# Modulation sums by VectorE and a small product, and retention values by three products of high and low parts

## What was changed

1. **Modulation sums.** When `weigh` has finished a chunk, VectorE transposes its accumulator in blocks of 32 x 32 and sums over 32 columns (`row_sums`). `extra` now multiplies these sums by a constant matrix of ones at every 32nd place (`every`, 128 x 32, made once at the start), in four products that write 32 partitions each; `mod_sums` only adds the bias.
2. **Placing.** 10 chunks instead of 12 are weighed in the heads, 10 instead of 8 in the feed-forward, and the places of `weigh`, `extra` and `mod_sums` move with them.
3. **Retention values.** ScalarE rounds the scores (`PT_HI`) and the values (`VN_HI`) to high parts, VectorE takes the low parts (`PT_LO`, `VN_LO`), and `values` makes three fp32r products where there was one f32 product.

```diff
 EXTRA = [(0, n) for n in range(4, 12)] + [(1, n) for n in range(12)]
-EARLY = 12
+EARLY = 10
+EXTRA_AT = (2, 4, 6, 9, 11, 15, 16, 19)
...
+        def turned_sums(c):
+
+            return (at(3072, 1024) if c < EARLY else at(6144, 1024)), st[:, 32 + 32 * (c % 2):64 + 32 * (c % 2)]
...
+        PT_LO = sb("PT_LO", [P, 6, 256], F32R, arena_at)[:, :, :]
+        VN_HI = sb("VN_HI", [P, 4, 512], F32R, arena_at + 4 * 4096)[:, :, :]
+        PT_HI = [big_hi[:, 2048 * h:2048 * h + 1536].rearrange("p (a b) -> p a b", a=6) for h in range(RH)]
+        VN_LO = [big_lo[:, 2048 * h:2048 * (h + 1)].rearrange("p (a b) -> p a b", a=4) for h in range(RH)]
...
+                act.wait_ge(sem["sc_read"], h + 1)
+                if h == RH - 1:
+                    act.wait_ge(sem["ada_used"], 2 * EARLY - 1)
+                act.activation(PT_HI[h], PT, ACT.Copy).then_inc(sem["pt_high"], 1)
                 used(f"vb{h}")
-                act.activation(VN[:, :, :], ps[:, a:a + 4, :], ACT.Copy).then_inc(sem["v_read"], 1)
+                act.activation(VN_HI, ps[:, a:a + 4, :], ACT.Copy).then_inc(sem["v_read"], 1)
...
@@ -1300,6 +1316,7 @@
             stt = dve.scalar_tensor_tensor
             dve.memset(const[:, C_SZ:C_SZ + 256], 0.0).then_inc(sem["sz_set"], 1)
             dve.wait_ge(sem["cols_full"], 2)
+            dve.wait_ge(sem["ident_in"], 16)
...
+            dve.tensor_reduce(every[:, :], ident.rearrange("p (q n) -> p n q", q=4), AX.X, ALU.add)
...
-                m = mod[:, d, 4 * n:4 * n + 4, 0:r]
-                dve.tensor_reduce(m.rearrange("p j m -> p m j"), ps[:, b:b + r, :].rearrange("p m (j n) -> p m j n", j=4), AX.X, ALU.add)
-                drain()
-                op(m, m, bias, ALU.add).then_inc(sem["mod_ready"], 1)
+                sums = bank(b)[:, 0:4 * r].rearrange("p (m j) -> p j m", m=r)
+                op(mod[:, d, 4 * n:4 * n + 4, 0:r], sums, bias, ALU.add).then_inc(sem["mod_ready"], 1)
+
+            def row_sums(c):
+
+                assert s.count("extra") >= c - 1
+                r = len(rows_of(c))
+                turned, sums = turned_sums(c)
+                drain()
+                dve.transpose(turned[:, 0:512 * r], acc_of(c)[0][:, 0:r, :].rearrange("p m n -> p (m n)"))
+                drain()
+                dve.tensor_reduce(sums[:, 0:16 * r], turned[:, 0:512 * r].rearrange("p (g n) -> p g n", n=32), AX.X, ALU.add).then_inc(sem["row_sums"], 1)
+                drain()
...
-                    assert s.count("extra") >= (c - 1 if c < EARLY else c)
...
                     i.then_inc(sem["ada_used"], 1)
+                    if ks[-1] == KD - 1:
+                        row_sums(c)
...
+            def value_low(h):
+                drain()
+                dve.wait_ge(sem["v_read"], h + 1)
+                lo(VN_LO[h], ps[:, head_banks(h)[0]:head_banks(h)[0] + 4, :], VN_HI).then_inc(sem["v_low"], 1)
...
+                if h:
+                    value_low(h - 1)
                 weigh()
                 ahead(f"qa{h}")
-                weigh()
                 if h:
...
@@ -1486,11 +1520,6 @@
                 ahead(f"qb{h}")
                 if h:
                     on_lo(h - 1)
-                else:
-                    weigh()
...
                     mod_sums(b)
-                    ahead(f"g0{h}")
-                    weigh()
+                ahead(f"g0{h}")
+                weigh()
+                if h:
                     mod_sums(b + 2)
-                    weigh()
-                    ahead(f"g1{h}")
+                weigh()
+                ahead(f"g1{h}")
+                weigh()
+                if h != 1:
                     mod_sums(b)
-                else:
-                    mod_sums(b)
-                    ahead("g10")
...
-                weigh()
+                dve.wait_ge(sem["pt_high"], h + 1)
+                lo(PT_LO, PT, PT_HI[h])
...
+            value_low(3)
             ahead("o0")
...
                 up(i)
-                if i in (3, 6, 9, 12):
+                if i in EXTRA_AT:
                     mod_sums(4 if i % 2 else 6)
-                weigh(2 if i % 3 == 2 else 3)
+                weigh(4 if i in (4, 9) else 3)
...
             for i in range(15, 22):
                 up(i)
-                if i in (15, 19):
-                    mod_sums(4 if i % 2 else 6)
-                weigh((3, 3, 2, 0, 2, 2, 2)[i - 15])
+                if i in EXTRA_AT:
+                    mod_sums(4)
+                weigh(3)
             ahead("e0")
...
-            mod_sums(0)
+            weigh()
...
             ahead("e3")
+            mod_sums(4)
+            mod_sums(6)
...
             def extra(b):
 
                 c = s.next("extra") - 1
-                acc, done = acc_of(c)
-                pe.wait_ge(sem["ada_used"], done)
-                for m in rows_of(c):
-                    for j in range(4):
-                        i = turn(bank(b + m)[:, j * P:(j + 1) * P], acc[:, m, j * P:(j + 1) * P])
+                n = 4 * len(rows_of(c))
+                pe.wait_ge(sem["row_sums"], c + 1)
+                for q in range(4):
+                    i = pe.matmul(ps[32 * q:32 * q + 32, b, 0:n], every[:, :], turned_sums(c)[1][:, 0:4 * n].rearrange("p (g q) -> p g q", q=4)[:, :, q], start=True, stop=True)
                 i.then_inc(sem["at_full"], 1)
...
             def values(h):
                 a = head_banks(h)[0]
-                pe.wait_ge(sem["v_read"], h + 1)
-                pe.wait_ge(sem["sc_read"], h + 1)
+                pe.wait_ge(sem["v_low"], h + 1)
                 for t in range(4):
                     keys = [(0, 0), (1, 1), (2, 2), (3, 3)] if t < 2 else [(4, 2), (5, 3)]
                     for n, (m, j) in enumerate(keys):
-                        i = pe.matmul(bank(a + t), PT[:, m, (t % 2) * P:(t % 2 + 1) * P], VN[:, j, :], start=(n == 0), stop=(n == len(keys) - 1))
+                        c = slice((t % 2) * P, (t % 2 + 1) * P)
+                        pe.matmul(bank(a + t), PT_HI[h][:, m, c], VN_HI[:, j, :], start=(n == 0), stop=False)
+                        pe.matmul(bank(a + t), PT_LO[:, m, c], VN_HI[:, j, :], start=False, stop=False)
+                        i = pe.matmul(bank(a + t), PT_HI[h][:, m, c], VN_LO[h][:, j, :], start=False, stop=(n == len(keys) - 1))
                 i.then_inc(sem["rpv_full"], 1)
...
-                extra(b + 2)
+                if h:
+                    extra(b + 2)
...
-                extra(b)
+                if h != 1:
+                    extra(b)
...
-                        if t == 0 and cols_at:
-                            extra(cols_at)
...
-            up(2)
-            up(3)
-            extra(4)
-            for i in range(4, 14):
+            for i in range(2, 14):
                 up(i)
-                if i in (6, 9, 12):
+                if i in EXTRA_AT:
                     mod_read()
                     extra(4 if i % 2 else 6)
...
-                if i in (15, 19):
+                if i in EXTRA_AT:
                     pe.wait_ge(sem["xa_read"], 3)
                     mod_read()
-                    extra(4 if i % 2 else 6)
+                    extra(4)
...
-            strip(4, "e2", hid, 19, 3, (0,), False, False)
+            used(strip(4, "e2", hid, 19, 3, range(3), False, True))
             pe.wait_ge(sem["gm_ready"], 22)
-            extra(0)
-            used(strip(4, "e2", hid, 19, 3, (1, 2), False, True))
-            mod_read()
             used(strip(0, "e3", hid, 11, 4, range(4), True, False))
             pe.wait_ge(sem["xa_read"], 4)
-            last_strip("e4", 4, "e5", 3, hid, 15, None, True)
+            extra(4)
+            extra(6)
+            last_strip("e4", 4, "e5", 3, hid, 15, True)
```

More of the change, by code:

```diff
@@ L222, in build @@
         st = sb("st", [P, 176])
+        every = sb("every", [P, 32])
         ps = ctx.enter_context(nc.psum_tensor("ps", [P, 8, 512], F32))
@@ L229, in build @@
                  "rstd_ready", "on_hi", "on_lo", "ident_in", "sz_set", "cols_full", "cols_read", "c_in",
-                 "xt_full", "xt_read", "xm_ready", "h_part", "front_used", "xc_in", "ada_used", "row_ready", "at_full",
-                 "mod_ready", "qk_half", "qk_read", "g_read", "sc_full", "sc_read", "v_read",
+                 "xt_full", "xt_read", "xm_ready", "h_part", "front_used", "xc_in", "ada_used", "row_ready", "at_full", "row_sums",
+                 "mod_ready", "qk_half", "qk_read", "g_read", "sc_full", "sc_read", "v_read", "v_low", "pt_high",
                  "rpv_full", "on_ready", "ot_full", "ot_mul", "xa_read", "x0_ready",
@@ L568, in _ @@
             for c in range(EARLY):
-                if c in (5, 11):
+                if c == 5:
                     for m in range(2):
-                        gate_row(m if c == 5 else 2 + m, 2 if c == 5 else 8, 0, 2 if c == 5 else 5, m)
+                        gate_row(m, 2, 0, 2, m)
                 for j in range(2):
@@ L575, in _ @@
                     load(c, j)
+            for m in range(2):
```

(15 more changed lines are left out.)

## What the kernel has to compute

```
def modulate(x, shift, scale):
    return rms_norm(x) * (1.0 + scale) + shift

def chunk_retention(q, k, v, log_gamma, s0):
    ...
        att = jnp.einsum('bihd,bjhd->bhij', qc, kc) * d_intra
        o = jnp.einsum('bhij,bjhv->bihv', att, vc) + jnp.einsum('bihd,bhdv->bihv', qc, s) * d_cross
...
def first_block(...):
    s_lat = jax.nn.silu(c)[:, None, :]
    s_ctx = jax.nn.silu(c_ctx)[None, None, :]
    for i in range(DEPTH):
        mod_l = jnp.split(s_lat @ ada_w[i] + ada_b[i], ADA_CHUNKS, axis=-1)
        mod_c = jnp.split(s_ctx @ ada_w[i] + ada_b[i], ADA_CHUNKS, axis=-1)
        h_lat = modulate(x_lat, mod_l[0], mod_l[1])
        h_ctx = modulate(x_ctx, mod_c[0], mod_c[1])
        # layer 0: retention mixer; layer 1: differential attention; after each a SwiGLU feed-forward
...
```

## The kernel as it stood

| what | before |
|---|---|
| median of 3 runs | 2001.05 us (2000.29 to 2001.33) |
| the profiled execution: time, span in the trace | 2000.79 us, 1999.0 us |
| TensorE products (PE) busy | 1969.6 us, 99%, 10289 instructions |
| TensorE weight loads (PEld) busy | 1647.0 us, 82% |
| VectorE (DVE) busy | 1307.4 us, 65% |
| ScalarE (ACT) busy | 845.2 us, 42% |
| chain that ended last, by engine | PE 88%, DVE 5%, ACT 2% |
| granted TensorE clock | 0.998 |

### Profiler output for the unedited kernel

The page is one execution under the profiler, slowest core; times in us unless marked ns, Lnnn a source line. Parts: engine busy times, 40 slices in busy tenths (PEclk is TensorE's granted clock), DMA queues, the critical chain, the costliest instruction groups (busy, mean ns, idle before and its releaser), DMA issues.

```text
span 1999.0 us, 25463 instructions
## 1 busy us (share of the span) xinstructions
PE 1969.6 (99%) x10289; PEld 1647.0 (82%) x10289; DVE 1307.4 (65%) x1561; ACT 845.2 (42%) x1006; POOL 75.7 (4%) x130
## 2 busy tenths in 40 slices
PE   8999999999999999999999999999999999999998
PEld 6878778788888888877778888898888888988886
DVE  4887978555554453677776655676865677687565
ACT  5332332124232222446665544564544446445442
POOL 0000000000111001000000000000000000000000
PEclk9999999999999999999999999999999999999999
DMA  9544444253644343332156655544665455546552
GB/s 357 198 135 147 147 152 157 93 178 92 205 143 158 111 136 125 116 106 85 64 145 193 195 186 183 173 166 148 229 197 194 159 191 170 174 168 217 195 188 75
DMA packets 251527, 322.36 MB, mean 161 GB/s; under 512 B 10369, under 2 KB 166322, under 8 KB 250642
## 3 DMA queue, kind: packets, MB, share of 16 engines
q1 hardware_dynamic: 235152, 262.77, 40.5%
q0 software_dynamic: 15184, 56.31, 8.3%
q10 hardware_dynamic: 1074, 1.66, 0.2%
HBM read 319.62 MB, written 1.07 MB: 160 GB/s over the span
## 4 chain that ended last, share of the span: by engine, by line
PE 88%; DVE 5%; ACT 2%; DVEq 2%; issue 1%; DMA 1%; ACTq 0%; SPq 0%
PE ps L2374 13%; PE ps L2375 13%; PE ps L2350 6%; PE ps L2922 6%; PE ps L3183 6%; PE ps L2388 5%; PE ps L2384 5%; PE ps L2385 5%; PE ps L2837 4%; PE ps L2298 3%; PE ps L3186 3%; PE ps L2453 2%; PE ps L2928 2%; PE ps L2932 2%; PE ps L2929 2%; PE ps L2840 2%
## 5 line engine op out<-in xcount | busy, mean ns | idle before, releaser
L1277 DVE TENSOR_TENSOR w_lo<-raw,w_hi 128x2048 fp32r<-128x2048 f32 (+1 forms) x236 | 534.6, 2270 | 211.0 <-ACT w_hi L644 210.5
L644 ACT ACTIVATE w_hi<-raw 128x2048 fp32r<-128x2048 f32 (+1 forms) x236 | 446.7, 1897 | 261.8 <-PE ps L2350 164.7
L2374 PE MATMUL ps<-w_hi,big_hi 128*128 128x512 f32 x760 | 298.2, 392 | 1.1 <-DVE big_lo L1762 0.9
L2375 PE MATMUL ps<-w_hi,big_lo 128*128 128x512 f32 x760 | 296.1, 390 | 0.0
L2384 PE MATMUL ps<-hT_hi,w_hi 128*128 128x512 f32 (+1 forms) x512 | 191.7, 379 | 1.0 <-issue 1.0
L2385 PE MATMUL ps<-hT_lo,w_hi 128*128 128x512 f32 (+1 forms) x512 | 190.2, 376 | 0.0
L2374 PEld LDWEIGHTS ps<-w_hi,big_hi 128*128 128x128 f32 x760 | 142.8, 188 | 30.3 <-DVE big_lo L1762 1.1
L2375 PEld LDWEIGHTS ps<-w_hi,big_lo 128*128 128x128 f32 x760 | 142.8, 188 | 28.8 <-issue 0.2
L3183 PE MATMUL ps<-h_both,w_hi 128*128 128x512 f32 x512 | 127.9, 392 | 0.0
L1399 DVE SCALAR_TENSOR_TENSOR raw<-front,const,raw 128x512 f32<-128x512 f32 x168 | 118.8, 748 | 7.0 <-issue 1.3
L2388 PE MATMUL ps<-hT_hi,w_lo 128*128 128x512 f32 (+1 forms) x512 | 119.8, 376 | 0.9 <-DVE w_lo L1277 0.9
(11 more groups left out here) (317 smaller groups left out, 3153.7 us busy)
## 6 DMA issues: line engine op xcount, KB each, us to landing
raw<-ffn_w_in SPq DMA_DIRECT2D x88, 512.0 KB, 5.1
raw<-w_in SPq DMA_DIRECT2D x80, 512.0 KB, 4.6
raw<-w_up SPq DMA_DIRECT2D x64, 512.0 KB, 4.7
raw<-w_down SPq DMA_DIRECT2D x64, 512.0 KB, 4.5
raw<-ret_w_in SPq DMA_DIRECT2D x48, 512.0 KB, 5.5
front<-ada_w POOLq DMA_DIRECT2D x24, 1024.0 KB, 5.5
raw<-ffn_w_out SPq DMA_DIRECT2D x40, 512.0 KB, 4.6
raw<-ada_w POOLq DMA_DIRECT2D x64, 256.0 KB, 4.1
```

What stands on the lines that cost most here:

```text
L644: act.activation(SPLIT_HI[PAIR_OF[u]][:, 0:m], raw[:, RAW_OF[u], 0:m], ACT.Copy).then_inc(sem["hi_ready"], 1)
L1277: op(SPLIT_LO[PAIR_OF[u]][:, 0:m], raw[:, RAW_OF[u], 0:m], SPLIT_HI[PAIR_OF[u]][:, 0:m].bitcast(F32), ALU.subtract).then_inc(sem["lo_ready ...
L2374: pe.matmul(out, x[0][:, t * P:(t + 1) * P], w, start=start, stop=False)
L2375: pe.matmul(out, x[1][:, t * P:(t + 1) * P], w, start=False, stop=False)
```

## A guess before measuring

The prediction took TensorE, busy 99% of the span, to bound the kernel, as long as VectorE keeps up. It summed 2001 - 6.9 (values) - 4 (sums) + 1 (new waits) to about 1991 us, range 1984 to 1999 us.

## On the chip

About level: a run takes 0.14% more time than it did.

| what | before | after |
|---|---|---|
| median of 20 runs | 2000.84 us (2000.16 to 2002.13) | 2003.36 us (2002.51 to 2005.43) |
| ratio, 95% interval | | 1.0014 (1.0007 to 1.002) |
| span of the profiled execution | 1999.0 us | 2002.3 us |
| TensorE products busy | 1969.6 us, 99% | 1961.1 us, 98% |
| VectorE busy | 1307.4 us, 65% | 1343.7 us, 67% |

The kernel became 2.5 us slower, although TensorE is busy 8.5 us less. Both savings on TensorE are in the trace. This is the timeline of TensorE after the change (start us, length us, engine, line, operation): the retention values of head 0, first and last records, where the earlier trace rows has 24 f32 records.

What follows compares the result with a forecast made beforehand.

Steps and rivals of the forecast that it cites:

- I expect only about 1 us of new waits: TensorE waiting for VectorE's added work: only about 1 us, added to the forecast time.
- its idle time: VectorE, while TensorE works: idle 79.1 us before its splits and 52.4 us before its weighing, to take the new work.
- the distance of the values from what they need: Retention values in the heads: they come 11 us of other products after what they wait for.
- The sums: Modulation sums on TensorE: chunks costing about 14 us become 10 us in all, so 4 us less.
- the 0.5 us estimated from 512 columns: Modulation sums: eight records with 4 or 8 columns take 0.5 us a chunk; with 512 columns they took 1.07 us.
- The values: Retention values in four heads: 36 products in 8.2 us replace 9.90 us of f32 products, 6.9 us less in all.
- the 11 us forecast: TensorE's gain before new waits: 6.9 us from the retention values and 4 us from the modulation sums.
- The rival that was named: Ten feed-forward chunks make VectorE's step 1 us longer than TensorE's 11 us, 22 steps: 2013 us; slower had chance 0.06.

## Looking back

### Why the prediction was wrong

The prediction was 1991 us (1984 to 1999), from 2001 us before; measured were 2003.36 us, 2.5 us slower.

- **The main cause** is one wait that the change itself built. Where a head has a third chunk, TensorE writes the scores to a bank (a buffer for its results) from which VectorE must first read that chunk's modulation sums. The change put that 0.17 us read behind a weighing (5.88 us in the first head) and, in two of the three heads that now have such a chunk, behind the transpose and sum of the next chunk, 2.5 us. In these three heads the scores waited 13.0 us in all (5.70, 5.34 and 1.98 us), and they ran 5.3 us longer, at a granted clock of down to 0.50 behind the two long waits. With only the read moved ahead of the weighing, the kernel took 1985.69 us, 15.8 us less than before the change. And the kernel before with only a weighing put ahead of that read became 5.5 us slower (2006.95 against 2001.46 us).
- **The step that failed** is "I expect only about 1 us of new waits". It let VectorE's new work go into its idle time, and rested besides on the distance of the values from what they need. The waits for the low parts of the values did stay at 0.5 us; the wait for the bank was 13.0 us. Neither of the two reasons speaks of that bank. The idle time is a sum over stretches, and it lies in front of other operations. What had to be compared is in the timeline of the kernel before: in the first head VectorE had done with the bank 3.8 us before the scores started (90.85 and 94.67 us), and the diff put more than 8 us in front of it.
- **The clock** was left out of the sum. Waits of 5.70 and 5.34 us were followed by a granted clock near 0.5; the scores' 96 records were busy 26.7 us instead of 21.4. The trace of the kernel before had such a case to read: at its start TensorE was idle for 4.91 us, and from 25 to 30 us the granted clock was 0.51.
- **The terms of the gain were too small, not wrong in kind.** The sums were put at 4 us and saved 7.8 us (the kernel with the sums and their placing, f32 values and the read moved ahead took 1993.21 us, that before 2001.01 us): the eight small records hold TensorE 0.18 us, against the 0.5 us estimated from 512 columns. The Trainium skill, "TensorE: Matmul & The Clock Gate", Part 3, says that products whose results go to different groups of 32 partitions run at the same time; records this close fit that, but no run here separates it from the small number of columns. The values were put at 6.9 us and saved 7.5 to 8.0 us: each head's products got 1.6 us shorter, and the product behind them lost its delay of about 0.4 us, which the prediction did not count. So the gain without the wait, 15.8 us, was larger than the 11 us forecast, and 18.3 us of wait and clock turned it into a loss of 2.5 us.
- **The rival that was named didn't happen.** The feed-forward, with ten chunks instead of eight, was said to make VectorE the slower engine there, by 1 us in each of 22 steps. From 470 to 800 us VectorE is busy 183.4 us of 330 us after, 159.2 us before, and TensorE's waits there are 1.6 us in all after, 0.9 us before.
- **That VectorE as a whole is too loaded** is not the cause: with the values put back to one f32 product the wait was still 13.0 us, and with the read moved up it was gone at the same load. But the room is small. The parts of the values in the kernel before, with its 12 chunks in the heads, took 2028.15 us (24.0 us of waits for the low parts), and 2014.69 us with the low parts ahead of the weighing (13.7 us of waits one step later). With ten chunks in the heads, the new sums and the read moved ahead, the parts fit in (1985.69 us). That moving two chunks to the feed-forward is by itself what makes the room is likely, but no run shows it apart from the new sums.

### What to carry to other kernels

When work moves on an engine off the critical path, list each thing that the critical engine takes from it (also the reads that free a bank), and compare, at that point of the timeline before, the slack with what now stands ahead; busy shares and sums of idle time don't show it. Put the short operation that another engine waits for ahead of the long one that nobody waits for. And when a wait of some us on TensorE is priced, count the slow clock that can stand behind it: here 5.3 us behind 13.0 us of waits, and 6.5 us behind waits as long in the version with f32 values.

### What the runs showed of the hardware

- Behind idle times of TensorE of 5.70 and 5.34 us the granted clock was near 0.5 for some us. So it was behind waits of 4.6 us in the kernel before with the parts of the values added and made ahead of a weighing, where the 16 transposes of a head's values took 3.68 us instead of 1.91.
- A wait of 1.98 us went either way. In the changed kernel the 24 score records behind it took 5.06 us at a granted clock of 1.00; in the same kernel with f32 values they took 6.76 us, with a granted clock of 0.50 from 364 to 367 us. So the length of a wait alone did not settle its price. Behind waits of 1.55 us and less, in the kernel before with a weighing put ahead of the read, the clock stayed at 1.00.
- An fp32r product of 512 columns that follows f32 records or transposes holds TensorE longer than its like: 0.63 us behind the f32 values (128.80 to 129.43 us before), 0.31 us behind the transposes (89.10 to 89.41 us before), 0.33 us behind the small products, against 0.23 us in a row of its own kind.
- VectorE's transpose of 128 x 1024 f32 took 1.25 us, as long as a sum over as many elements (1.22 us).
